# A decoder layer on one core: last tile's split order, two-part first products and interleaved weight splits at the entry of the feed-forward loop

### What does this kernel compute?

```python
ALPHA = 2 ** 0.25                      # DeepNorm, D_MODEL = 1024, D_FF = 2816
mix = o.reshape(b, t, N_HEADS * V_HEAD) @ w['w_a_out']
x = layer_norm(ALPHA * x + mix, ln_g[0, 0], ln_b[0, 0])

def conv_ffn(x, prev, w_up, w_conv, b_conv, w_down):
    h = x @ w_up                                   # 1024 -> 5632
    h, new_state = causal_dwconv(h, prev, w_conv)
    h = h + b_conv
    a, g = h[..., :D_FF], h[..., D_FF:]
    return (jax.nn.silu(g) * a) @ w_down, new_state

x = layer_norm(ALPHA * x + f, ln_g[0, 1], ln_b[0, 1])
```

### What was edited?

In `mix`, TensorE does the transposes of the last but one tile ahead of `first_up(0)`, and `first_up(1)` comes in two parts of four of its eight steps, with the last tile's transposes between them. VectorE does the subtractions of tile 6 (in order of work) inside the norm of the last tile instead of ahead of it. ScalarE's work on the last tile writes both `athi` halves first, and the scaled copies, each after VectorE's subtraction, behind them. In `ffn`, ScalarE splits only weight piece 1 ahead of the first round; it splits piece 2 ahead of the eviction of the third product group and piece 3 ahead of the evictions of piece 1. VectorE's subtraction for piece 3 comes after the first convolution. GpSimd's wait for all four hi parts stands ahead of its first split of the next round instead of ahead of everything.

```diff
--- before.py
+++ after.py
@@ -1576,27 +1576,29 @@
                                                    z[0:r, i % 3, (4 * half + k) * P:(4 * half + k + 1) * P], m.ident[0:r, 0:r])
                     last.then_inc(tr, 1)
 
-            def first_up(c):
+            def first_up(c, ks=range(KD)):
 
                 pe.wait_ge(m.us_hi, 1)
                 pe.wait_ge(m.us_lo, 1)
                 pe.wait_ge(t_lo, 2 * (MIX.index((CH * c + CH - 1) // P) + 1))
                 pe.wait_ge(z_ok, TT - 1)
                 x = slice(CH * c, CH * c + CH)
-                for k in range(KD):
+                for k in ks:
                     nc.tensor.matmul(ps[:, c, 0:CH], m.u0_hi[:, k, :], m.athi[:, k, x], start=k == 0, stop=False)
                     nc.tensor.matmul(ps[:, c, 0:CH], m.u0_hi[:, k, :], m.atlo[:, k, x], start=False, stop=False)
                     last = nc.tensor.matmul(ps[:, c, 0:CH], m.u0_lo[:, k, :], m.athi[:, k, x], start=False, stop=k == KD - 1)
-                last.then_inc(m.up, 1)
+                if ks[-1] == KD - 1:
+                    last.then_inc(m.up, 1)
 
             out_samples()
             for i in range(TT - 2):
                 out_proj(i + 2)
                 transposes(i)
+            transposes(TT - 2)
             first_up(0)
-            transposes(TT - 2)
-            first_up(1)
+            first_up(1, range(0, 4))
             transposes(TT - 1)
+            first_up(1, range(4, KD))
 
         @block.scalar
         def _(act):
@@ -1608,6 +1610,17 @@
                     k4 = slice(4 * half, 4 * half + 4)
                     nc.scalar.activation(m.ot[:, k4, cols(i)], src, ACT.Copy, scale=ALPHA)
                     nc.scalar.activation(m.athi[:, k4, cols(i)], src, ACT.Copy).then_inc(t_hi, 1)
+
+            def x1_t_last():
+
+                u = 2 * (TT - 1)
+                src = [ps[:, 4 + (u + half) % 4, :].rearrange("p (k c) -> p k c", k=4) for half in range(2)]
+                for half in range(2):
+                    act.wait_ge(tr, u + half + 1)
+                    nc.scalar.activation(m.athi[:, 4 * half:4 * half + 4, cols(TT - 1)], src[half], ACT.Copy).then_inc(t_hi, 1)
+                for half in range(2):
+                    act.wait_ge(t_lo, u + half + 1)
+                    nc.scalar.activation(m.ot[:, 4 * half:4 * half + 4, cols(TT - 1)], src[half], ACT.Copy, scale=ALPHA)
 
             def split_o(i):
                 nc.scalar.activation(m.athi[:, :, cols(i)], m.ot[:, :, cols(i)], ACT.Copy).then_inc(o_hi, 1)
@@ -1628,7 +1641,7 @@
                     nc.scalar.activation(m.u0_hi[:, :, :].rearrange("p k c -> p (k c)"), m.stage[:, 0, :], ACT.Copy).then_inc(m.us_hi, 1)
                 if i >= 1:
                     x1_t(i - 1)
-            x1_t(TT - 1)
+            x1_t_last()
 
         @block.vector
         def _(dve):
@@ -1680,6 +1693,8 @@
                 dve.wait_ge(c_in, 32)
                 nc.vector.scalar_tensor_tensor(out=zi, in0=zi, scalar=mv[0:r, 0:1], in1=gb[0:r, 0, :],
                                                op0=ALU.subtract, op1=ALU.mult).then_inc(n_ok, 1)
+                if i == TT - 1:
+                    x1_t(TT - 3)
                 dve.wait_ge(var_ok, i + 1)
                 dve.wait_ge(std_ok, i + 1)
                 refined_rsqrt(nc, rstd[0:r, :], std[0:r, :], var[0:r, :], tmp[0:r, :], chain, settle)
@@ -1689,7 +1704,7 @@
                 if i == 2:
                     dve.wait_ge(m.us_hi, 1)
                     lo(m.u0_lo[:, :, :].rearrange("p k c -> p (k c)"), m.stage[:, 0, :], m.u0_hi[:, :, :].rearrange("p k c -> p (k c)")).then_inc(m.us_lo, 1)
-                if i >= 1:
+                if i >= 1 and i != TT - 2:
                     x1_t(i - 1)
             x1_t(TT - 1)
 
@@ -1848,6 +1863,8 @@
                 states_in(n, 0, first)
                 states_in(n, 1, first)
                 states_out(n, 0, 3)
+                if first:
+                    pool.wait_ge(us_hi, 4)
                 if not last:
                     split(n + 1, 0, UP * n + 3)
                 states_in(n, 2, first)
@@ -1869,7 +1886,6 @@
                 if not last:
                     split(n + 1, 3, UP * n + 12)
 
-            pool.wait_ge(us_hi, 4)
             iteration(0, True, False)
             with pool.Fori(1, ITERS - 1) as n:
                 iteration(n, False, False)
@@ -2014,6 +2030,10 @@
 
         @block.scalar
         def _(act):
+            def first_split(pc):
+                act.wait_ge(u_in[pc % 2], (pc // 2 + 1) * 16)
+                nc.scalar.activation(u_hi[pc][:, :, :], ust[:, pc % 2, :, :], ACT.Copy).then_inc(us_hi, 1)
+
             def piece(n, pc, first):
                 i, j = pc % 2, pc // 2
                 if not (first and pc < 2):
@@ -2023,6 +2043,8 @@
                     unit = 3 * pc + c
                     act.wait_ge(up, UP * n + unit + 1)
                     src = ps[:, unit % 4, 0:CH]
+                    if first and unit == 2:
+                        first_split(2)
                     if c < 2:
                         nc.scalar.activation(u[i][:, 2 + CH * c:2 + CH * c + CH], src, ACT.Copy).then_inc(ev, 1)
                     else:
@@ -2047,6 +2069,8 @@
 
             def iteration(n, first):
                 piece(n, 0, first)
+                if first:
+                    first_split(3)
                 piece(n, 1, first)
                 gate(n, 0)
                 piece(n, 2, first)
@@ -2103,9 +2127,7 @@
                 nc.scalar.activation(u_hi[0][0:r, :, :], eighths(y_sums(t)), ACT.Square, bias=neg[0:r, t:t + 1],
                                      accum_out=ssq[0:r, t:t + 1]).then_inc(sums_ok, 1)
 
-            for pc in range(1, 4):
-                act.wait_ge(u_in[pc % 2], (pc // 2 + 1) * 16)
-                nc.scalar.activation(u_hi[pc][:, :, :], ust[:, pc % 2, :, :], ACT.Copy).then_inc(us_hi, 1)
+            first_split(1)
             act.wait_ge(z_ok, 1)
             iteration(0, True)
             with act.Fori(1, LAST) as n:
@@ -2190,7 +2212,9 @@
                 if not first:
                     adds(n - 1, range(DN // 2))
                 conv(n, 0)
-                if not first:
+                if first:
+                    split(0, 3)
+                else:
                     adds(n - 1, range(DN // 2, DN))
                 if not last:
                     split(n + 1, 0)
@@ -2211,7 +2235,7 @@
             for a in u:
                 last = nc.vector.memset(a[:, 0:2], 0.0)
             last.then_inc(z_ok, 1)
-            for pc in range(1, 4):
+            for pc in range(1, 3):
                 split(0, pc)
             iteration(0, True, False)
             with dve.Fori(1, LAST) as n:
```

### What does the profiler show before the change?

How to read it: one execution, slowest core, us unless ns; L and a number is a source line. 1 busy time by engine, 2 the same in 40 slices (tenths; PEclk the granted TensorE clock), 3 DMA queues, 4 the chain that set the end, 5 groups by cost and what they waited for, 6 DMA issues and landing times. The chain is left out here.

```text
span 1633.5 us, 29599 instructions
## 1 busy us (share of the span) xinstructions
PE 1590.1 (97%) x10341; PEld 1406.7 (86%) x10341; DVE 934.7 (57%) x1813; ACT 586.0 (36%) x1280; POOL 194.7 (12%) x305
## 2 busy tenths in 40 slices
PE   7989999999998999999999999999999999999997
PEld 6988878888886566657889999999999999999995
DVE  4665666656665555545665455645546455455556
ACT  5455655556554333322223131221312213131145
POOL 1000000000000420000003021120211202112001
PEclk9999999999999999999999999999999999999998
DMA  6111111011113765533113020220202111021003
GB/s 207 57 29 30 28 24 24 13 28 26 30 46 119 236 204 169 172 105 94 43 57 108 27 65 13 64 64 26 64 13 64 59 31 51 26 64 36 16 27 116
DMA packets 151135, 109.18 MB, mean 67 GB/s; under 512 B 54791, under 2 KB 139973, under 8 KB 150904
## 3 DMA queue, kind: packets, MB, share of 16 engines
q1 hardware_dynamic: 148488, 101.76, 21.2%
q0 software_dynamic: 1968, 5.59, 1.1%
q10 hardware_dynamic: 576, 0.52, 0.1%
HBM read 101.88 MB, written 10.14 MB: 69 GB/s over the span
## 5 line engine op out<-in xcount | busy, mean ns | idle before, releaser
L1889 PE MATMUL banks<-act_hi,up_hi 128*128 128x352 f32 (+2 forms) x1040 | 336.3, 323 | 3.9 <-PEq L1497 2.9
L1890 PE MATMUL banks<-act_lo,up_hi 128*128 128x352 f32 (+2 forms) x1040 | 335.8, 323 | 0.0
L1891 PE MATMUL banks<-act_hi,up_lo 128*128 128x352 f32 (+2 forms) x1040 | 335.6, 323 | 0.0
L1889 PEld LDWEIGHTS banks<-act_hi,up_hi 128*128 128x128 f32 x1040 | 196.0, 188 | 4.4 <-issue 3.1
L1890 PEld LDWEIGHTS banks<-act_lo,up_hi 128*128 128x128 f32 x1040 | 195.9, 188 | 0.0
L1891 PEld LDWEIGHTS banks<-act_hi,up_lo 128*128 128x128 f32 x1040 | 195.7, 188 | 0.0
L2182 DVE TENSOR_TENSOR o_t<-o_t,banks 128x352 f32<-128x352 f32 x240 | 120.9, 520 | 94.4 <-PE banks L1891 94.1
L2161 DVE SCALAR_TENSOR_TENSOR conv_out<-conv_in,conv_now,conv_out 128x1072 f32<-128x1072 f32 x42 | 64.6, 1537 | 186.0 <-ACT conv_out L2036 186.0
L1018 DVE TENSOR_REDUCE neg_max<-banks 128x1 f32<-128x896 f32 (+7 forms) x128 | 96.7, 756 | 116.8 <-PE banks L804 116.2
L2027 ACT ACTIVATE conv_in<-banks 128x352 f32<-128x352 f32 x84 | 36.3, 458 | 336.1 <-PE banks L1891 333.8
L1889 PE MATMUL banks<-gated_hi,down_hi 128*128 128x352 f32 x480 | 155.8, 325 | 0.0
(11 more groups left out here) (338 smaller groups left out, 3089.2 us busy)
## 6 DMA issues: line engine op xcount, KB each, us to landing
weight_stage<-in_w_f_up SPq DMA_DIRECT2D x44, 512.0 KB, 4.6
c_stage<-in_cache_kv_latent SPq DMA_DIRECT2D x140, 128.0 KB, 2.2
down_stage<-in_w_f_down SPq DMA_DIRECT2D x22, 512.0 KB, 4.2
head_weights_stage<-in_cache_kv_latent SPq DMA_DIRECT2D x56, 128.0 KB, 2.2
rope_query_tab<-in_cache_kv_latent SPq DMA_DIRECT2D x56, 128.0 KB, 2.2
o_t<-in_x_prompt SPq DMA_DIRECT2D x8, 512.0 KB, 3.7
rope_rows<-in_cache_k_rope SPq DMA_DIRECT2D x256, 16.0 KB, 2.0
wo_stage<-in_w_a_out POOLq DMA_DIRECT2D x8, 512.0 KB, 4.4
```

Source lines behind the costliest of these rows:

```text
L1889: nc.tensor.matmul(o, ws[0], xs[0], start=first, stop=False)
L1890: nc.tensor.matmul(o, ws[0], xs[1], start=False, stop=False)
L1891: return nc.tensor.matmul(o, ws[1], xs[0], start=False, stop=last)
```

### How long did it take before?

| | |
|---|---|
| median of 3 runs | 1637.94 us |
| profiled execution | 1635.36 us |
| span in the profile | 1633.5 us |
| mean granted TensorE clock | 0.994 |
| TensorE busy | 1590.1 us (97%) |
| VectorE busy | 934.7 us (57%) |
| ScalarE busy | 586.0 us (36%) |
| GpSimd busy | 194.7 us (12%) |

### What happened to the run time?

The kernel needs nearly the same time, 0.37% less.

The changed kernel takes 1631.82 us (median of 10 runs, 1627.18 to 1633.69) against 1637.57 us for the kernel before (median of 10, 1634.15 to 1640.49). The ratio is 0.9963, with a 95% interval of 0.9954 to 0.9973: 6.1 us faster, between 4.4 and 7.5.

A forecast was written before the change was run, and what follows sets the result against it. The prediction took TensorE to bound this stretch, standing still only where the last tile's norm hands over. Its three terms, 2.0, 1.3 and 1.1 us, summed to 4.4 us (0.27%), giving 1633.5 us, range 1631.8 to 1636.6.

The forecast's parts named there:

- First term: End of the mixer block: with the last tile's norm about 3.1 us earlier, the block should end 2.0 us earlier.
- Second term: Start of the loop: with under 1 us of idleness the half clock should mostly not come, 1.3 us.
- Third term: First eviction in the loop: interleaved with ScalarE's weight splits it comes early, so TensorE's wait goes, 1.1 us.
- The counter-case: Loop's start: half clock still comes, VectorE's later first-round splits hold up a product group; about 1638.5 us, no faster or slightly slower.

### Why was the prediction right in its direction and short in its size?

**Main cause.** The kernel became faster because TensorE, busy 97% of the time, lost three holes between the end of the mixer block and the 50th product of the feed-forward loop (the seam): 2.2 us at the hand-over from block to loop, 1.6 us of half clock behind it and 1.3 us of waiting for the first eviction, 5.1 us in the two traces. The timed gain is 6.1 us (4.4 to 7.5). Distances below are counted from the start of the last projection product, which lies ahead of everything that the change touches.

**The time.** Forecast were 1633.5 us with a range from 1631.8 to 1636.6. The median came out at 1631.82 us, on the low edge, and the ratio of 0.9963 applied to the kernel before's 1637.57 us gives 1631.5 us, below it. "Faster by over 0.2%" was right.

**The step that failed** is the sizing of the sum's terms, most of all the second. The half clock at the loop's start was put at 1.3 us, and its disappearance measured 1.6. The other two terms were short by 0.2 and 0.16 us, all three on the same side, so that 4.4 us were forecast where the traces show 5.1. Of the 2.0 us between 1633.5 and 1631.5 us this is 0.7. Another 0.4 come from the starting point: the forecast counted from 1637.94 us, a median of three runs, and ten runs gave 1637.57. The remaining 1.0 us is shown by no trace and stays open.

**First term: an earlier end of the mixer block, forecast 2.0 us, measured 2.2.** The last tile's norm was to start before VectorE's subtractions for an earlier tile, and half of a product group was to cover the last tile's splits. The mechanism held: the norm of the last tile starts 0.44 us behind the last projection product's start instead of 3.58, and half of a product group covers the work of ScalarE and VectorE on the last tile. Both parts are needed. With the whole second product group ahead of the last tile's transposes, TensorE idled 2.6 us ahead of the loop and restarted 13.64 us behind the last projection product (11.70 in the changed kernel, 13.90 before); with VectorE's subtractions back ahead of the last tile's norm it restarted at 13.65 us. ScalarE's new order for the last tile is worth 0.3 us (restart at 11.98 us without it). The normalised tile came 8.05 us behind the last projection product, as forecast; ScalarE's scaled copies, which end the block, were done 0.2 us sooner than forecast, and that is the shortfall.

**Second term: no half clock at the loop's start, forecast 1.3 us, measured 1.6.** The estimate was cut down because the fall was to stay away "mostly". The window of the kernel before shows the whole price: 12 products in 3.2 us where 22 run at full clock, so ten products of 0.16 us, 1.6 us. The cause was right for this place: when the kernel with the loop's part of the change alone got 16 dummy products in its 2.9 us hole, with the same transfers and the same meeting of engines, the granted clock stayed at 1.00 and the 49th product of the loop came 1.4 us sooner. At the seam the granted clock was 0.50 (1.2 of 2.4 GHz) after 2.9 and 2.6 us of idleness, and 1.00 after 0.45, 0.7 and 0.9 us and after a wait of 2.1 us. The Trainium skill, page "TensorE: Matmul & The Clock Gate", section "HAM oscillation — how this bites in real kernels", describes this pattern for transfer waits: a wait between bursts of products throttles TensorE again, and the next burst starts cold. The traces here agree at the seam, with 12 to 13 products in 3.2 us behind a wait against 22; elsewhere in them a wait for a transfer was not always followed by the half clock (below). The same page, section "Wait — 56ns, not 53.3ns?", gives the spacing of back-to-back products as columns over 1.2 GHz when cold, and over 2.4 GHz plus about 2.5 ns when warm; for 352 columns that is an estimate of 293 and 149 ns from that page. The trace of the kernel before agrees with the first (0.29 us) and shows 0.16 us in place of the second; the sums here use the measured 0.16.

**Third term: no wait for the first eviction, forecast 1.1 us, measured 1.26.** The wait of 0.99 us and its hand-over of 0.3 us in the kernel before were to go, and went; the term was rounded down from its own rows. With the loop's change alone, which lets ScalarE evict the first group ahead of its last two weight splits, that wait was gone and 1.3 us were gained by the loop's 97th product.

**What the sum did not see: the holes hang together.** The forecast added three separate terms. They add only because all three are filled. With the mixer's part of the change alone, the loop as before, the loop started 2.2 us earlier and at full clock, so TensorE reached the first eviction 3.8 us sooner. But ScalarE's weight splits ahead of that eviction wait for transfers, and these came only 1.9 us sooner. TensorE waited 2.9 us there instead of 1.0, and the half clock (0.50) that came at the end of this wait cost 1.3 us more. By the 97th product 0.6 us were left. The mixer's part alone brings 0.6 us, the loop's alone 1.3, both together 5.1. Whoever had priced the mixer's part alone with the same two terms, 3.3 us, would have been wrong by 2.7 us.

**The counter-case** was that half clock might still come, around the new short waits, and that VectorE's later weight subtractions might hold up a product group. Neither happened in the trace: TensorE's only wait between 835 and 870 us is the 0.7 us at the hand-over, and behind the 97th product the lead stays between 5.1 and 5.5 us.

**What stays open.** The timed gain lies 1.0 us above the 5.1 us of the traces, within its interval. The timed gains of the mixer's part alone (1.8 us against 0.6 in the trace by the 97th product), the loop's part alone (2.5 against 1.3), the whole change with the second product group in one piece (3.6 against 1.6), the loop's part with 16 dummy products at the hand-over (3.6 against 2.7) and the whole change with the last tile's norm late again (3.6 against 3.2) also lie above their traces, that of the whole change with ScalarE's old order (4.3 against 4.8) below. For the group in one piece the 1.6 us lie outside the timed interval of 2.3 to 5.1; the others lie inside theirs. No run assigns these differences to a place.

Each kernel has one trace, and the half clock does not fall alike in every execution of the same code. Ahead of the change all kernels are the same, yet the half-clock stretches begin at 26 and 101 us in the trace of the kernel before and at 98 and 505 us in that of the changed one. At 25 us both traces have a wait for a transfer, the changed kernel first:

```profile
24.95 1.09 PE L256 MATMUL banks<-ident,o_t 128*128 128x128 f32 x8 [3.50 <-DMA o_t<-in_x_prompt]
25.00:30.00 5.00, 5.00 (x38) 1.00 0.68 166
```

```profile
25.13 1.09 PE L256 MATMUL banks<-ident,o_t 128*128 128x128 f32 x8 [2.93 <-DMA o_t<-in_x_prompt]
25.00:30.00 5.00, 4.87 (x24) 0.66 0.55 150
```

The longer wait left the clock at 1.00, the shorter one was followed by half clock. So the length of a hole does not settle alone whether half clock follows, and how often it falls at the seam in each kernel is not shown. The seam's 1.6 us are the price where it falls. The two profiled executions also lie 2.8 us apart ahead of the change; over the traces of all eight kernels the start of the last projection product spreads over 4.6 us.

### What carries over to other kernels?

A hole on the bounding engine is worth its own length plus what the clock loses behind it where half clock follows, but only if the next wait does not swallow it: look for the next event whose time another engine or a transfer sets (here the weight split that waits for its transfer to land), and count from there. Where engines meet at the end of a stage, keep half of a product group back and put the last tile's transposes ahead of it, and pull the last tile's norm ahead of any work that it doesn't need. Where spans of single executions differ by more than the effect, lay the traces side by side at fixed instructions and compare distances.

### What did the runs show of the hardware?

The half clock moved with the hole: with the mixer's part of the change alone the granted clock was 1.00 behind the loop's first product (22 products in 3.2 us), and 0.50 behind the 2.9 us wait that ended 10.8 us later (9 products in 2.7 us). With VectorE's subtractions back ahead of the last tile's norm, a wait of 2.07 us with products at full rate ahead of it, eight transposes and 12 products behind it and then 0.67 us of idleness left it at 1.00. A wait of 3.50 us near the start of the changed kernel left it at 1.00 too, where one of 2.93 us at the same place of the kernel before was followed by 0.50. Sixteen products whose result nobody reads took 2.83 us of otherwise idle TensorE, delayed the loop's first product by 0.17 us and brought the 49th product of the loop 1.4 us forward.
